# Folding the decay into the keys and moving work around the two ends of the attention stage, in a two-layer hybrid decoder step

## The edit

- The key-like tiles `dB`, `dK` are multiplied by each chunk's whole decay (`ended`) into `dBe`, `dKe`, at the end of the preparation beside the input streams. The state is multiplied by the same decay once, ahead of its additions, for the prompt in each chunk and for the samples once for all; only the diagonal blocks are added.
- The masked copies `ux` and `vx` (one sample's tokens each) are made by ScalarE, with the mask as scale, in place of VectorE and GpSimd.
- The group norm is done in two column parts; the prompt's sums stand in the samples' tile. The transposes of keys and values for the attention (`rows_of`) stand among the state updates, and the state's last copies are shared by ScalarE and VectorE.
- The values of the last sample come ahead into `cX`, in the room of `xT`, and `xT` is read back afterwards. The last pair's probabilities are transposed into four banks. The first output block's weights are split before the last values are weighted, and its first products are done in two column parts.
- GpSimd clears the `lora` tiles at the start, before its sums of squares.

```diff
...
+        dBe, dKe = cl, aa
...
+        vx = place("vx", [NS, NB, 512], RH)
+        ux = [place("ux0", [NS, NB, 256], RX + 10240), place("ux1", [NS, NB, 256], RW + 16384)]
+        ysqt = place("ysqt", [P, 4, TOK], RW)
+        rstd = place("rstd", [P, TOK], RW + 5120)
...
+        cX = place("cX", [P, 10, 512], RX)
...
+                if kind == "out":
+                    sp.wait_ge(sem["pvq"], 12 * (l + 1))
+                    for g in range(4):
+                        ks = slice(4 * g, 4 * g + 4)
+                        sp.dma_start(xT[:, ks], kept[:, ks]).then_inc(sem["xback"], 16)
...
+                    ahead = last and b % 2 == 1
+                    if ahead:
+                        s = sem["cX"]
...
-                sp.dma_start(xT[:], kept).then_inc(sem["xback"], 16)
+                for quad in range(3):
+                    cache(NB - 1, "V", quad)
...
+                        if q < LASTQ:
+                            cache(2 * q + 1, "V", quad)
+                        elif quad == 2:
+                            sp.dma_start(ckc[1][:], I["cache_c_v"][l, NB - 1].rearrange("r h d -> r (h d)")).then_inc(sem["cK2"], 16)
...
         def _(pool):
+            for i in range(4):
+                z = pool.memset(lora[i][:], 0.0)
+            z.then_inc(sem["zero"], 1)
...
-            for i in range(4):
-                z = pool.memset(lora[i][:], 0.0)
-            z.then_inc(sem["zero"], 1)
...
-                pool.wait_ge(sem["Y"], 3 * (l + 1))
-                for f in range(4):
-                    if f >= 2:
-                        pool.wait_ge(sem["Se"], 4 * l + f - 1)
-                    for h2 in range(2):
-                        cols = slice((2 * f + h2) * HD, (2 * f + h2 + 1) * HD)
-                        a = pool.tensor_tensor(vx[f % 2][:, h2], vt[0:NS, cols].unsqueeze(1).broadcast_to([NS, NB, HD]),
-                                               C("own", NS).unsqueeze(2).broadcast_to([NS, NB, HD]), ALU.mult)
-                    a.then_inc(sem["vx"], 1)
...
                     act.activation(tat[:, 0:4 * nt].rearrange("p (f c t) -> p c f t", f=4, t=HD), PS[:, 4:4 + nt // HD, 0:256].rearrange("p c (f t) -> p c f t", f=4), ACT.Copy).then_inc(sem["TAc"], 1)
+                act.wait_ge(sem["tokc"], 12 * (l + 1))
+                own = C("own", NS)
+                for b in range(NB):
+                    a = act.activation(vx[:, b], vt[0:NS, :], ACT.Copy, scale=own[:, b:b + 1])
+                a.then_inc(sem["vx"], 1)
+                take("gnc")
+                act.activation(ysqt[:, :, PROMPT], yy[:, :, PROMPT], ACT.Square).then_inc(sem["ysq"], 1)
                 take("U1", 4)
                 act.activation(nvs[NS:2 * NS, :], PS[NS:2 * NS, 7, :], ACT.Copy).then_inc(sem["U1c"], 1)
-                take("gnc")
-                act.activation(dA[:], yy[:], ACT.Square).then_inc(sem["ysq"], 1)
-                take("gv")
-                act.activation(dB[:, 0], PS[:, 0, 0:TOK], ACT.Sqrt, scale=1.0 / HD, bias=C("gneps")).then_inc(sem["gsd"], 1)
-                for r in range(9):
-                    take("So")
-                    for h2 in range(2):
-                        rows, cols = slice(h2 * HD, h2 * HD + HD), slice(h2 * HD, h2 * HD + HD)
-                        src = PS[rows, 4 + r % 4, :].rearrange("p (f j) -> p f j", f=4)[:, :, cols]
-                        dst = Sout[rows, r] if r < 8 else SoutP[rows]
-                        a = act.activation(dst, src, ACT.Copy)
-                    a.then_inc(sem["Soc"], 1)
-                for q in range(9):
+                def masked(g):
+                    for b in range(NB):
+                        a = act.activation(ux[g][:, b], uu[0:NS, g * 256:(g + 1) * 256], ACT.Copy, scale=own[:, b:b + 1])
+                    a.then_inc(sem["ux"], 1)
+                def root_of(bank, cols):
+                    take("gv")
+                    act.activation(rstd[:, cols], PS[:, bank, 0:cols.stop - cols.start], ACT.Sqrt, scale=1.0 / HD, bias=C("gneps")).then_inc(sem["gsd"], 1)
+                def rows(q):
                     take("kv")
                     n = 512 if q % 3 < 2 else 256
                     nt = P if q < 6 else NS
-                    act.activation(tk[q % 3][0:nt, q // 3, :], PS[0:nt, 4 + q % 4, 0:n], ACT.Copy).then_inc(sem["kvc"], 1)
+                    act.activation(tk[q % 3][0:nt, q // 3, :], PS[0:nt, 7 - q % 2, 0:n], ACT.Copy).then_inc(sem["kvc"], 1)
+                act.wait_ge(sem["Uc"], 5 * (l + 1))
+                masked(0)
+                root_of(5, PROMPT)
+                masked(1)
+                take("gnc")
+                act.activation(ysqt[:, :, SAMPLE], yy[:, :, SAMPLE], ACT.Square).then_inc(sem["ysq"], 1)
+                root_of(6, SAMPLE)
+                for q in range(9):
+                    rows(q)
+                for r in range(9):
+                    take("So")
+                    src = PS[0:HD, 4 + r % 4, :].rearrange("p (f j) -> p f j", f=4)[:, :, 0:HD]
+                    act.activation(Sout[0:HD, r] if r < 8 else SoutP[0:HD], src, ACT.Copy).then_inc(sem["Soc"], 1)
...
+                        b0 = r if q == LASTQ else 6 + r % 2
...
                 act.wait_ge(sem["pvq"], 12 * l + 9)
+                act.wait_ge(sem["ktp"], TURNS * 4 * (l + 1))
+                _, _, _, n0, _, kts, nd = seg(l, "out")
+                split(n0, 0, 0, kts, nd)
                 for g, t0 in enumerate((QA, BR, QC, QC + 4)):
                     act.activation(hh[:, 4 * g:4 * g + 4, 0:SEQ], pT[:, t0:t0 + 4, 0:SEQ], ACT.Copy).then_inc(sem["hh"], 1)
-                act.wait_ge(sem["pvq"], 12 * (l + 1))
-                _, _, _, n0, _, kts, nd = seg(l, "out")
-                split(n0, 0, 0, kts, nd)
...
-                done(tt(dR[:], dR[:], xr, ALU.mult), "abkr")
...
+                def ended(x, y):
+                    chunks = lambda z: z[:, :, PROMPT].rearrange("p f (c t) -> p f c t", c=4)
+                    tt(chunks(y), chunks(x), pc[:, :, 0:4].unsqueeze(3).broadcast_to([P, 4, 4, HD]), ALU.mult)
+                    samples = lambda z: z[:, :, SAMPLE].rearrange("p f (c t) -> p f c t", c=NB)
+                    return tt(samples(y), samples(x), pc[:, :, 4:12].unsqueeze(3).broadcast_to([P, 4, NB, TS]), ALU.mult)
+                done(ended(dB, dBe))
+                yield
+                done(ended(dK, dKe), "abkr")
...
+                def centred(cols, sums):
+                    return stt(yy[:, :, cols], sums, -1.0 / HD, yy[:, :, cols], ALU.mult, ALU.add)
...
                                 if f == 1:
+                                    take("gn")
+                                    done(centred(PROMPT, PS[:, 2:4, :].rearrange("p b (f t) -> p (b f) t", f=2)), "gnc")
+                                if f == 3:
                                     rotated(8)
...
                         if tau < 2:
-                            rotated(4 + 2 * tau + c, 0)
-                            take("Sm")
                             ps = PS[:, 1, :].rearrange("p (f i) -> p f i", f=4)
                             old, new = (S0P, S0Q) if c == 0 else (S0Q, S0P)
-                            done(tt(new[:], old[:], ps, ALU.add))
                             ch = 2 * tau + c
-                            for f in range(4):
-                                a = stt(new[:, f], new[:, f], pc[:, f, ch:ch + 1], C("headones"), ALU.mult, ALU.mult)
+                            done(tt(new[:], old[:], pc[:, :, ch:ch + 1].broadcast_to([P, 4, P]), ALU.mult))
+                            take("Sm")
+                            for h in halves():
+                                a = tt(new[h, :, h], new[h, :, h], ps[h, :, h], ALU.add)
                             done(a, "SP")
-                            rotated(4 + 2 * tau + c, 1)
+                            rotated(4 + 2 * tau + c)
+                    if tau == 2:
+                        break
...
-                own = C("own", NS).unsqueeze(2).broadcast_to([NS, NB, HD])
-                def expand(f):
-                    for h2 in range(2):
-                        cols = slice((2 * f + h2) * HD, (2 * f + h2 + 1) * HD)
-                        a = tt(ux[f % 2][:, h2], uu[0:NS, cols].unsqueeze(1).broadcast_to([NS, NB, HD]), own, ALU.mult)
-                    done(a, "ux")
-                expand(0)
+                for h in halves():
+                    s0 = S0T[h, :, :, h]
+                    a = tt(s0, s0, pc[h, :, 4:12].rearrange("p f b -> p b f").unsqueeze(3).broadcast_to([HD, NB, 4, HD]), ALU.mult)
+                done(a)
+                take("Y")
+                done(dve.tensor_copy(yy[:, :, SAMPLE], PS[:, YB[0], 0:256].rearrange("p (f t) -> p f t", f=4)), "Yc")
+                take("gn")
+                done(centred(SAMPLE, PS[:, 1, 0:256].rearrange("p (f t) -> p f t", f=4)), "gnc")
                 take("sht")
                 done(dve.tensor_copy(shr[:], PS[0:126, 6, 0:P]), "shrc")
-                take("gn")
```

(200 more changed lines are left out.)

26 lines of the change are left out of this document (14 added, 12 removed).

## The computation

```python
# D_MODEL 2048, SEQ 256 (prompt), DEC_BATCH x DEC_SEQ = 8 x 8 (samples), DEPTH 2, heads of 64
h = rms_norm(x, g_mix)
qa, ka, va, pb, qc, kc, vc = split(h @ w_in)          # q, k rotated
oa = dilated_attention(qa, ka, va)    # 8 heads; samples also read 2048 cached rows
ob, wkv, shift = rwkv7_time_mix(pb)   # 8 heads
oc = window_attention(qc, kc, vc)     # 16 query heads, 2 kv heads, sinks, window 128
x = x + concat(oa, ob, oc) @ w_out
x = x + (silu(h2 @ w_gate) * (h2 @ w_up)) @ w_down    # h2 = rms_norm(x, g_ffn)

# inside rwkv7_time_mix, per token and head:
sa = S @ (-kk)
S = S * decay + outer(sa, b) + outer(v, k)
y = S @ r
y = group_norm(y) * lnx_w + lnx_b     # per head of 64
y = (y + bonus) * g
```

## The kernel as it stood

| what | value |
|---|---|
| time, median of 3 | 3416.36 us (3415.45 to 3416.66) |
| profiled execution, its time and span | 3412.39 us, 3410.6 us |
| TensorE products, weight loads (busy) | 3258.1 us (96%), 3059.5 us (90%) |
| VectorE, ScalarE, GpSimd (busy) | 1715.8, 1190.5, 113.2 us |
| granted TensorE clock, whole span | 0.979 |
| layer 1, 411 to 460 us: TensorE busy, clock | 39.55 of 49 us, 0.64 |
| layer 1, 651 to 682 us: TensorE busy, clock | 23.02 of 31 us, 0.72 |

### Its profile

How to read it: one execution, slowest core, us unless ns; L and a number is a source line. 1 busy time by engine, 2 the same in 40 slices (tenths; PEclk the granted TensorE clock), 3 DMA queues, 4 the chain that set the end, 5 groups by cost and what they waited for, 6 DMA issues and landing times.

```text
span 3410.6 us, 60680 instructions
## 1 busy us (share of the span) xinstructions
PE 3258.1 (96%) x24966; PEld 3059.5 (90%) x24966; DVE 1715.8 (50%) x2271; ACT 1190.5 (35%) x1573; POOL 113.2 (3%) x225
## 2 busy tenths in 40 slices
PE   7999888899999999999999998888999999999998
PEld 6999745599999999999999986557999999999998
DVE  4465573355555454454545665614555544545544
ACT  3342156433322222232434311754432222223234
POOL 1000021000000000000000001100000000000000
PEclk9999889899999999999999998999999999999999
DMA  6553036765554554554565610576655555545554
GB/s 194 164 127 72 2 140 222 253 145 154 149 148 138 159 148 140 158 151 139 146 198 141 136 27 2 191 283 191 151 148 148 148 142 158 151 139 159 138 145 132
DMA packets 847839, 501.16 MB, mean 147 GB/s; under 512 B 96512, under 2 KB 823056, under 8 KB 846992
## 3 DMA queue, kind: packets, MB, share of 16 engines
q1 hardware_dynamic: 847244, 499.01, 51.4%
q10 hardware_dynamic: 452, 0.11, 0.0%
HBM read 485.71 MB, written 13.37 MB: 146 GB/s over the span
## 4 chain that ended last, share of the span: by engine, by line
PE 89%; DVE 5%; ACT 3%; issue 1%; DMA 1%; ACTq 0%; SPq 0%; POOL 0%; DVEq 0%
PE PS L1380 86%; PE PS L1381 4%; ACT ktr L857 1%; DVE wl L934 0%; DVE psm L1249 0%; ACT psm L828 0%; DMA raw<-in_w_in 0%; DVE nm L1251 0%; DMA raw<-in_w_out 0%; ACT ppt L839 0%; ACT tk L821 0%; DVE pT L1055 0%; DMA sink<-in_c_sink 0%; DVE pT L1053 0%; ACT wh L629 0%
## 5 line engine op out<-in xcount | busy, mean ns | idle before, releaser
L629 ACT ACTIVATE wh<-raw 128x2048 fp32r<-128x2048 f32 (+1 forms) x408 | 711.7, 1744 | 1246.0 <-PE PS L1380 1223.7
L934 DVE TENSOR_TENSOR wl<-raw,wh 128x2048 fp32r<-128x2048 f32 (+1 forms) x408 | 851.8, 2088 | 390.7 <-ACT wh L629 390.2
L1380 PE MATMUL PS<-fh,wh 128*128 128x320 f32 x2816 | 870.6, 309 | 0.0
L1380 PE MATMUL PS<-fh,wl 128*128 128x320 f32 x2816 | 870.2, 309 | 0.0
L1380 PE MATMUL PS<-fl,wh 128*128 128x320 f32 x2816 | 870.2, 309 | 0.0
L1380 PE MATMUL PS<-hh,wh 128*128 128x320 f32 x1664 | 519.6, 316 | 20.0 <-DVE wl L934 20.0
L1380 PEld LDWEIGHTS PS<-fh,wh 128*128 128x128 f32 x2816 | 528.5, 188 | 0.2
L1380 PEld LDWEIGHTS PS<-fl,wh 128*128 128x128 f32 x2816 | 528.5, 188 | 0.2
L1380 PEld LDWEIGHTS PS<-fh,wl 128*128 128x128 f32 x2816 | 528.5, 188 | 0.0
L1380 PE MATMUL PS<-hh,wl 128*128 128x320 f32 x1664 | 511.2, 310 | 0.0
L1380 PE MATMUL PS<-hl,wh 128*128 128x320 f32 x1664 | 510.8, 310 | 0.0
(11 more groups left out here) (321 smaller groups left out, 2677.5 us busy)
## 6 DMA issues: line engine op xcount, KB each, us to landing
raw<-in_w_gate SPq DMA_DIRECT2D x88, 1024.0 KB, 5.7
raw<-in_w_up SPq DMA_DIRECT2D x88, 1024.0 KB, 5.7
raw<-in_w_down SPq DMA_DIRECT2D x128, 704.0 KB, 4.9
raw<-in_w_in SPq DMA_DIRECT2D x56, 1024.0 KB, 5.6
cK<-in_cache_a_k SPq DMA_DIRECT2D x80, 512.0 KB, 6.4
cV<-in_cache_a_v SPq DMA_DIRECT2D x60, 512.0 KB, 8.7
raw<-in_w_in SPq DMA_DIRECT2D x32, 512.0 KB, 5.4
raw<-in_w_out SPq DMA_DIRECT2D x32, 512.0 KB, 4.5
```

What stands on the lines that cost most here:

```text
L629: act.activation(wh[j][:, 0:kts], raw[j][:, 0:kts], ACT.Copy).then_inc(sem["wh"], 1)
L934: tt(wl[j][:, 0:kts], raw[j][:, 0:kts], wh[j][:, 0:kts].bitcast(F32), ALU.subtract).then_inc(sem["wl"], 1)
L1380: mm = lambda out, lhsT, rhs, start=True, stop=True: pe.matmul(out, lhsT, rhs, start=start, stop=stop, skip_group_check=True)
```

## On the chip

The kernel needs nearly the same time, 0.49% less.

The changed kernel took 3400.36 us (median; 3396.39 to 3401.5) against 3416.66 us of the kernel before in the same comparison: ratio 0.9951, interval 0.9940 to 0.9962. It is faster by 16.3 us, half of the 33 us forecast, and the time lies above the stated range.

The account below looks back on a forecast made before the run. The prediction took TensorE's short waits between small products, copies and mask steps of VectorE and ScalarE as the limit where the change acts. Its terms: 2 x (7 + 8) + 3 = 33 us less, 3383 us; range 3367 to 3398 us.

Parts of the forecast that it names:

- the attention's end: Last values and first output block: the 5.73 us wait goes and values start about 3 us earlier; 8 us less per layer.
- 32 more matmuls: First output block, done in two column parts: the added matmuls cost some 2 us.
- the time mixing: End of the mixing, head sums to first attention score (37.5 us): sums, copies and transposed rows rearranged; 7 us less per layer.
- idle time: End of the mixing: the prompt's 256 columns of sums are taken ahead into TensorE's idle time; no separate size.
- partly on the new path: End of the mixing: the added state scaling on VectorE and 24 masked copies on ScalarE partly lie there; no separate size.
- The start: Kernel start: clearing the low-rank tiles first lets the third weight block load earlier; 3 of 7.4 us saved, once.
- The strongest way to a slower time: State scaling and masked copies become the chain, output block's doubled matmuls at low clock: about 5 us lost per layer; slower 0.02.

## Review

### Why the prediction was half right

The forecast was 33 us less, the measurement 16.3 us less (ratio 0.9951, interval 0.9940 to 0.9962). The direction was right and most of the mechanisms named were found in the trace; the size was twice too large. The stretches below come from one profiled execution of each kernel; these two stand 11.0 us apart.

**The main cause of the gain is the attention's end.** With that part alone on the kernel before (the last sample's values fetched ahead, the last probabilities in four banks, the early split, the first output block in two column parts), the time fell from 3413.85 to 3402.55 us (ratio 0.9965). TensorE's wait of 5.73 us for VectorE's split of the output weights went, and the last values started 2.7 us behind the third pair's, where they had started 6.6 and 5.8 us behind. Between the third pair's values and the second output block 32.6 and 29.5 us became 25.9 and 25.2. The forecast had 8 us per layer; it got 6.7 and 4.3. Its own terms (the wait of 5.7 us and a start 3 us earlier, less 2 us for 32 more matmuls) add up to 6.7, not to 8. That the first layer got just that is luck, as two things that were not in the sum nearly cancelled:

- The early split turned into a wait of its own: VectorE did it ahead of weighting the last values, since the weights had only just been rounded, and TensorE waited 3.44 us there instead of 1.20 (3.70 instead of 1.19 in the second layer). With the order exchanged that wait became 1.19 and the stretch 24.2 us in the first layer.
- In the first layer the products of the last values had run partly at TensorE's lower level (80 of them took 6.24 us at a granted clock of 0.72); in the changed kernel they ran at 1.00, and from their start to the sums behind them 9.5 us became 6.5, without the wait. In the second layer they had stood at 1.00 before (4.52 us for the 80), so there was less to give.

The 32 more matmuls were priced at 2 us; the first output block took 3.0 and 1.6 us longer.

**The main cause of the shortfall is the time mixing**, for which 7 us per layer were forecast. The window that this was read from, from the head sums to the first attention score, did shrink, from 37.5 to 30.4 us in the first layer and from 38.0 to 29.0 in the second. But work and waits moved ahead of it. Counted from the product that takes in the state's read-out (`nvs`), the end of the mixing was shortened by 4.7 and 6.6 us only, and the tiles ahead of that became 3.3 and 7.0 us longer, so that in the profile the mixing as a whole gained 1.4 us in one layer and lost 0.5 in the other. Three steps failed:

- The prompt tiles had no term in the sum. The change moved one VectorE step of the rotation behind the state's update, and TensorE's next rotation waited 0.84 us for it in each tile. With that step alone put back, the two tiles took 84.7 and 84.8 us, where the changed kernel took 89.8 and 89.9 and the kernel before 87.7 and 86.1; the time was 3390.47 us against 3413.17 of the kernel before (ratio 0.9933, interval 0.9916 to 0.9949, which still overlaps the changed kernel's). The waits explain 1.7 of these 5.1 us; how the rest came about was not isolated.
- The prompt's sums were said to go into idle time. They stand on the chain: TensorE had 1.27 us of idle time there, the sums took 3.75 us at a granted clock of 0.50, and the stretch from the triangular product to the one that takes in `nvs` grew from 14.2 and 14.5 us to 15.8 and 15.6. This was read from the two traces and not isolated by a run.
- The scaling of the state "partly on the new path" got no price of its own for the wait that it makes. TensorE waited 3.02 us for the samples' outputs, where it had waited 0.59, and behind that pause it ran at the lower of its two levels: four state products took 1.97 us. The lower level as such was not new in this stretch (granted clock 0.67 and 0.75, and 0.70 and 0.75 in the kernel before); but it kept the shorter work from paying. With four unused products put into the pause and nothing else changed, four state products took 1.08 us, the stretch fell from 35.7 and 34.2 us to 28.4 and 28.3, and the time to 3388.79 us against 3413.85 of the kernel before (ratio 0.9921). From the difference of the two ratios, 0.9951 and 0.9921, that is an estimated 10 us of the 16.7 that were missing. Moving the scaling away instead cut the pause to 0.58 us but left another of 1.30, the products stayed at 1.97 us, and the stretch gained 2.7 us in one layer and nothing in the other.

The Trainium skill, "TensorE: Matmul & The Clock Gate", section "What's actually happening", says that the engine's clock has a half rate of 1.2 GHz and a full one of 2.4 GHz and that how busy the engine has just been decides between them. The trace agrees: the same four products stand at 1.97 and at 1.08 us, at granted clocks of 0.50 and 1.00.

**The start**, 3 us forecast, showed in the trace (the mixing began 3.7 us earlier). With GpSimd's clearing moved and nothing else, the kernel took 3413.06 us against 3413.85; the interval reaches from 4.8 us less to 2.0 us more, so whether the 3 us reach the end was not settled.

**What stays open.** The samples' attention took 114.7 us at clock 1.00 or some 117 at 0.97, in the kernel before too, where its two layers differ by that with the same instructions. The changed kernel had the longer form in both layers of its one profile; with one VectorE step of the mixing put back, the first layer showed 114.7 us again, so the loss can't be laid to the change. What decides which one comes was not found, and it is worth 2.5 us per layer. The strongest way to a slower time that was named, 3426 us, did not come. Of its causes the state's scaling did stand on the chain. ScalarE's masked copies did not, as TensorE had no wait ahead of the first state products. The 32 products of 64 columns took 3.7 us at a granted clock of 1.00, so the lower level was not what they cost.

### What to carry to other kernels

When work is taken off a chain of small products, price what is left at both of TensorE's levels, and look for the longest pause that the new order makes: here filling a pause of 3.02 us gave back about twice its length. Where such a pause can't be removed, a few products without use in it are a cheap test, and here they shortened the stretch by more than removing most of it. A saving that is read from one window needs a look at what the new order puts ahead of that window. A helper step moved within one engine's order needs a term of its own, in every stretch where it stands.

### What was not expected of the hardware

- Four unused products of 256 columns, 1.99 us in a pause of 3.02 us, shortened the 35 us around it by 7.3 and 6.0 us, with the granted clock up from 0.67 and 0.75 to 0.94.
- Behind two short pauses, of 0.58 and 1.30 us, around the outputs' sums four state products took 1.97 us, at a granted clock of 0.50. With the pause filled, one of 1.09 us stood ahead of the same sums, and the products behind took 1.08 us. In the kernel before, pauses of 2.27 us (first layer) and 2.15 us (second) stood ahead of four state products that took 1.98 and 1.08 us. The length of the last pause alone does not tell the level.
- Sixteen products of 64 columns took 1.87 us at a granted clock of 1.00, where sixteen of 256 columns took 2.16 us at 0.95.
